# Order of the first stage, and finer waits, in a decoder block on eight cores

**Trace summary.** The page is one execution under the profiler, slowest core; times in us unless marked ns, Lnnn a source line. Parts: engine busy times, 40 slices in busy tenths (PEclk is TensorE's granted clock), DMA queues, the critical chain, the costliest instruction groups (busy, mean ns, idle before and its releaser), DMA issues.

```text
span 2334.2 us, 34001 instructions; the slowest of 8 cores (2330.0 to 2334.2 us)
## 1 busy us (share of the span) xinstructions
PE 2248.4 (96%) x12118; PEld 1067.1 (46%) x12118; DVE 1029.9 (44%) x1558; ACT 659.0 (28%) x1126; POOL 571.0 (24%) x630
## 2 busy tenths in 40 slices
PE   6999899889999999999999999999999999999997
PEld 3544444444555444444444444444444444444443
DVE  5558788787998211111232331322322312324535
ACT  5446455666777210100112000000000000002433
POOL 0220000110776211111143122022021121124665
PEclk9999999999999999999999999999999999999998
DMA  9643142323041444343483374334443334464503
GB/s 234 167 87 63 29 78 53 65 45 73 15 78 29 82 81 82 73 76 74 88 214 73 59 120 83 74 73 77 79 79 73 73 73 81 75 116 73 91 10 136
DMA packets 33797, 192.60 MB, mean 83 GB/s; under 512 B 3681, under 2 KB 5089, under 8 KB 13665
## 3 DMA queue, kind: packets, MB, share of 16 engines
q0 software_dynamic: 23360, 154.94, 36.8%
q1 hardware_dynamic: 9554, 34.18, 4.4%
q10 hardware_dynamic: 720, 1.31, 0.2%
HBM read 336.96 MB, written 8.39 MB: 148 GB/s over the span
## 4 chain that ended last, share of the span: by engine, by line
PE 86%; DVE 6%; ACT 3%; issue 3%; POOL 1%; DMA 0%; DVEq 0%; SPq 0%; ACTq 0%; POOLq 0%
PE pb L605 52%; PE pb L998 13%; PE pb L613 12%; PE pb L790 2%; DVE arena L1447 1%; ACT arena L1125 1%; DVE arena L1539 1%; DVE arena L1412 1%; DVE arena L1555 1%; PE pair L710 1%; PE pb L1021 1%; DVE arena L1467 1%; PE pb L650 1%; PE pair L714 0%; PE pb L724 0%
## 5 line engine op out<-in xcount | busy, mean ns | idle before, releaser
L605 PE MATMUL pb<-arena 128*128 128x512 bf16 x5632 | 1222.7, 379 | 3.2 <-DVEq L556 2.2
L605 PEld LDWEIGHTS pb<-arena 128*128 128x128 bf16 x5632 | 550.9, 98 | 669.0 <-issue 6.7
L613 PE MATMUL pb<-arena 128*128 128x512 bf16 (+1 forms) x1760 | 396.6, 380 | 0.0
L998 PE MATMUL pb<-arena 128*128 128x512 bf16 x1408 | 305.0, 379 | 6.7 <-DVE arena L1731 6.7
L1333 ACT ACTIVATE arena<-pb 128x512 f32<-128x512 f32 x88 | 52.5, 599 | 787.4 <-DVE pb L1710 787.4
L1693 DVE TENSOR_TENSOR arena<-pb,arena 128x512 f32<-128x512 f32 x224 | 154.8, 691 | 226.5 <-PE pb L998 152.0
L613 PEld LDWEIGHTS pb<-arena 128*128 128x128 bf16 x1760 | 166.8, 99 | 190.6 <-issue 11.0
L998 PEld LDWEIGHTS pb<-arena 128*128 128x128 bf16 x1408 | 137.3, 98 | 174.6 <-issue 10.1
L1710 DVE TENSOR_TENSOR pb<-pb,arena 128x512 f32<-128x512 f32 x120 | 83.9, 700 | 284.4 <-PE pb L605 270.0
L1447 DVE SCALAR_TENSOR_TENSOR arena<-arena 128x1024 f32<-128x1024 f32 x132 | 172.2, 1304 | 27.6 <-ACT arena L1109 18.1
L1731 DVE TENSOR_TENSOR arena<-pb,arena 128x512 bf16<-128x512 f32 x88 | 60.9, 692 | 244.3 <-PE pb L605 244.3
(11 more groups left out here) (222 smaller groups left out, 1917.5 us busy)
## 6 DMA issues: line engine op xcount, KB each, us to landing
arena<-w_in POOLq DMA_DIRECT2D x52, 1024.0 KB, 9.3
arena<-w_gate POOLq DMA_DIRECT2D x22, 1024.0 KB, 8.9
arena<-w_up POOLq DMA_DIRECT2D x22, 1024.0 KB, 9.0
arena<-w_down POOLq DMA_DIRECT2D x20, 1024.0 KB, 9.0
arena<-xr SPq DMA_DIRECT2D x8, 1024.0 KB, 13.7
arena<-xpr SPq DMA_DIRECT2D x8, 1024.0 KB, 11.9
arena<-w_ssd_br POOLq DMA_DIRECT2D x8, 1024.0 KB, 8.7
arena<-w_o POOLq DMA_DIRECT2D x8, 1024.0 KB, 13.4
```

The costliest lines, as they stand in the source:

```text
L605: ins = e.matmul(out=bk[:, 0:MW], lhsT=wb[:, k, cb * 128:(cb + 1) * 128], rhs=src[:, k, tg * MW:(tg + 1) * MW], start=(k == 0), stop=(k == ...
L613: ins = e.matmul(out=bk[:, 0:b - a], lhsT=wb[:, k, cb * 128:(cb + 1) * 128], rhs=src[:, k, a:b], start=(k == 0), stop=(k == KC - 1))
L998: ins = e.matmul(out=bk[:, 0:MW], lhsT=wdn[cp][0][:, k, cb * 128:(cb + 1) * 128], rhs=ACTT[:, ring + k, tg * MW:(tg + 1) * MW], start=(k = ...
```

**Old kernel.**

| what | value |
|---|---|
| time, median of 3 runs | 2336.47 us (2334.06 to 2336.48) |
| the profiled execution: time, span | 2335.83 us, 2334.2 us |
| TensorE busy | 2248.4 us, 96% |
| VectorE, ScalarE, GpSimd busy | 44%, 28%, 24% |
| from 0 to 82 us (rows, v, k): TensorE busy | 16.28 + 41.23 us |
| from 82 to 180 us (q, vp, kp, dt, first convolution): TensorE busy | 94.27 of 98 us |
| from 230 to 580 us: TensorE busy | 326.4 of 350 us |
| TensorE waits for a paux bank (values, transposes of outputs and states, exponents) | 3.8 + 2.7 + 3.2 + 2.9 + 1.5 = 14.1 us |
| TensorE waits for ScalarE's exps ahead of the scores | 10.5 us in 10 waits |

**Computes.**

```python
u = rmsnorm(h, g_mix)
q, k, v, z, xbc, dt_raw, g_a, g_s = split(u @ w_in)      # 1024 256 256 2048 3072 32 2048 2048
attn = sliding_window_sink_attention(rope(q), rope(k), v, sinks)   # window 128, banded 128-blocks
out_a = attn @ w_attn_br
xs, bm, cm = split(silu(causal_depthwise_conv(xbc, conv_w, conv_b)))   # 4 taps
dt = softplus(dt_raw + dt_bias)
y = ssd_chunked(xs, dt, -exp(a_log), bm, cm) + d_skip * xs
out_s = rmsnorm(y * silu(z), g_ssd) @ w_ssd_br
h = h + (sigmoid(g_a) * out_a + sigmoid(g_s) * out_s) @ w_o
f = rmsnorm(h, g_ffn)
h = h + (silu(f @ w_gate) * (f @ w_up)) @ w_down
h = h + sigmoid(rmsnorm(h, g_ple) @ w_ple_gate) * (p @ w_ple_proj)
return rmsnorm(h, g_final)
```

**Change tried.** The first ticks are reordered to eight v products, then the four k products, then q. Rows 0 to 7 are prepared two tiles ahead of their transposes, and row 1 before the first tick; rows 8 to 15 are prepared one tick ahead of theirs (they were prepared with the transposes of the row before). VectorE copies both transposed halves. Both angle tables and both sines stand ahead of row 0 and row 1; the tables are spread at tick 8. Row 0 is loaded on ScalarE's queue, the first weight chunk is requested at once, the second when row 5 has landed, the next two at tick 8. The exponents of the decay have a ring of their own (lrb, on a bank of the states). The three remaining taps of a block run as two and one, in different ticks, and each silu one block later. The first wo product waits for the merge of its own half where there was a barrier; the first down product waits for its own half of the last up product.

```diff
@@ -455,7 +456,8 @@
         stb = Banks(pb[3:4], s_st, {"dve": s_st_dve})
-        trb = Banks(pb[3:6], s_tr, {"act": s_tr_act, "dve": s_tr_dve})
+        trb = Banks(pb[3:6], s_tr, {"dve": s_tr_dve})
+        lrb = Banks(pb[3:4], s_lrp, {"dve": s_lrp_dve})
         prb = Banks([pair], s_pair, {"act": s_pair_act})
...
@@ -480,10 +482,13 @@
 
-        QKV = ([("v", ti, 0) for ti in range(4)] + [("k", 0, 0), ("k", 1, 0)] + [("v", ti, 0) for ti in range(4, NT)] + [("k", 0, 1), ("k", 1, 1)]
+        QKV = ([("v", ti, 0) for ti in range(NT)] + [("k", b, tg) for tg in range(NG) for b in range(2)]
                + q_units(0) + [("vp", 0, 0), ("kp", 0, 0), ("kp", 1, 0)] + q_units(1) + q_units(2) + q_units(3) + [("dt", 0, 0)])
         ROWS = list(range(NT)) + [NJ - 1] + list(range(NT, NJ - 1))
-        TURN_AT = {0: 0, 1: 1, 2: 2, 3: 3, 5: 4, 6: 5, 7: 6, 8: 7, 13: 8, 18: 9, 20: 10, 22: 11, 24: 12, 26: 13, 28: 14, 30: 15}
+        TURN_AT = {t: t for t in range(NT)}
+        TURN_AT.update({13: 8, 18: 9, 20: 10, 22: 11, 24: 12, 26: 13, 28: 14, 30: 15})
+        ROWS_AT = {t: t + 2 for t in range(NT - 2)}
+        ROWS_AT.update({12: 8, 17: 9, 19: 10, 21: 11, 23: 12, 25: 13, 27: 14, 29: 15})
         LASTP = ROWS.index(NJ - 1)
...
@@ -662,7 +667,7 @@
                     for h in range(2):
-                        bk = claim(trb, ("u", i, h), "act" if h == 0 else "dve").bitcast(BF16)
+                        bk = claim(trb, ("u", i, h), "dve").bitcast(BF16)
                         if h == 0:
...
@@ -748,10 +752,12 @@
                     e.wait_ge(s_arep, i + 1)
-                    bk = claim(paux, ("lr", i), "dve")
+                    if i == 0:
+                        e.wait_ge(s_st_dve, stb.given["dve"])
+                    bk = claim(lrb, ("lr", i), "dve")
                     for c in range(4):
                         ins = e.matmul(out=bk[:, c * 128:(c + 1) * 128], lhsT=arep[:, c, :], rhs=C("tri"), start=True, stop=True)
-                    ins.then_inc(s_paux, 1)
+                    ins.then_inc(s_lrp, 1)
 
...
@@ -840,10 +846,9 @@
                         turn(TURN_AT[t])
-                    if t == 0:
+                    if t == NT:
+                        e.wait_ge(s_cstb, 10)
                         trig_spread()
-                    if t == 4:
-                        e.wait_ge(s_cstb, 10)
                     if t < X0:
...
@@ -952,11 +958,13 @@
                         end_chunk(ci)
-                barrier(e, "pe", 2)
+                e.drain().then_inc(s_end["pe"], 1)
                 for pc in range(8):
...
                         for tg in range(NG):
+                            if pc == 0 and cb == 0:
+                                e.wait_ge(s_mg, 8 * 2 * NG - NG + tg + 1)
                             proj(("wo", pc * 2 + cb, tg), "dve", wo, cb, KC, MG, tg)
...
@@ -990,9 +998,10 @@
                             if cp not in wdn:
                                 wdn[cp] = chunk(("down", gi, cp), "w_down", ch0, ch0 + gch, cp * 512, (cp + 1) * 512)
-                            e.wait_ge(s_acc_dve, acc.freed(("up", gi, gch // 2 - 1, 1, NG - 1)))
                             for cb in range(4):
                                 for tg in tgs:
+                                    if cp == 0 and cb == 0:
+                                        e.wait_ge(s_acc_dve, acc.freed(("up", gi, gch // 2 - 1, 1, tg)))
                                     bk = claim(acc, ("down", gi, cp * 4 + cb, tg), "dve")
                                     for k in range(gch):
...
@@ -1036,7 +1045,6 @@
                 e.dma_start(out=g1, in_=gmix_d.unsqueeze(0)).then_inc(s_gb, 16)
-                load_rows(0)
                 for r in range(4):
...
@@ -1077,12 +1085,6 @@
 
-                def turned_copy(i):
-
-                    key = ("u", i, 0)
-                    e.wait_ge(s_tr, trb.filled(key))
-                    e.activation(out=turned(i, 0), in_=trb.bank(key).bitcast(BF16).rearrange("p (k l) -> p k l", k=8), func=AF.Copy).then_inc(s_tr_act, 1)
-
                 def rope_copy(u, ncols):
...
@@ -1191,6 +1193,7 @@
 
+                e.dma_start(out=xrow[0], in_=xr_d[0]).then_inc(s_xl[0], 16)
                 e.wait_ge(s_cst, 16)
...
@@ -1198,21 +1201,16 @@
                     e.activation(out=gB[:, j * 512:(j + 1) * 512], in_=pacc.bank(key)[:, 0:512], func=AF.Copy).then_inc(s_pacc_act, 1)
                 row_rstd(0)
+                sines(cos4, sin4)
+                row_rstd(1)
                 open_v = None
                 for t in range(NTK):
                     what, a, b = TICKS[t]
-                    if t in TURN_AT:
-                        i = TURN_AT[t]
-                        if i == 0:
-                            turned_copy(0)
-                            sines(cos4, sin4)
-                        if i + 1 < NJ:
-                            row_rstd(i + 1)
-                        if i > 0:
-                            turned_copy(i)
                     if open_v is not None:
                         vcopy(open_v, open_v[1] + 1 if open_v[0] == "v" else 0)
                     open_v = (what, a, b) if what in ("v", "vp") else None
+                    if t in ROWS_AT:
+                        row_rstd(ROWS_AT[t])
                     if what in ("q", "k"):
                         rope_copy((what, a, b), MW)
...
@@ -1413,9 +1411,10 @@
 
-                    key = ("u", i, 1)
-                    e.wait_ge(s_tr, trb.filled(key))
-                    e.tensor_copy(out=turned(i, 1), in_=trb.bank(key).bitcast(BF16).rearrange("p (k l) -> p k l", k=8)).then_inc(s_tr_dve, 1)
+                    for h in range(2):
+                        key = ("u", i, h)
+                        e.wait_ge(s_tr, trb.filled(key))
+                        e.tensor_copy(out=turned(i, h), in_=trb.bank(key).bitcast(BF16).rearrange("p (k l) -> p k l", k=8)).then_inc(s_tr_dve, 1)
 
...
@@ -1439,11 +1438,11 @@
 
-                def taps(n):
+                def taps(n, j0, j1):
                     blk = CONVB[n][1]
...
                     e.wait_ge(s_tap, n + 1)
-                    for j in range(1, 4):
+                    for j in range(j0, j1):
                         ins = e.scalar_tensor_tensor(out=cacc[s], in0=pre[s][:, j:j + TK], scalar=C("convw", blk * 4 + j, blk * 4 + j + 1), in1=cacc[s], op0=ALU.mult, op1=ALU.add)
...
@@ -1503,13 +1502,13 @@
                     key = ("lr", i)
-                    ps = paux.bank(key)
-                    e.wait_ge(s_paux, paux.filled(key))
+                    ps = lrb.bank(key)
+                    e.wait_ge(s_lrp, lrb.filled(key))
                     chain(e.tensor_copy(out=sp1, in_=ps))
...
                     step_free = e.tensor_copy(out=sp2, in_=spx)
-                    step_free.then_inc(s_paux_dve, 1)
-                    e.wait_ge(s_paux_dve, paux.freed(key))
+                    step_free.then_inc(s_lrp_dve, 1)
+                    e.wait_ge(s_lrp_dve, lrb.freed(key))
                     if i >= 1:
...
@@ -1559,10 +1558,10 @@
                 angles(trig, sin4, 0.0)
+                angles(trig, cos4, math.pi / 2.0)
                 e.wait_ge(s_csc, 16)
...
                 u_rows(0)
-                angles(trig, cos4, math.pi / 2.0)
                 for dst, src in ((rotmb, CS("rotm")), (quadb, C("quad")), (dhi, C("dcol")), (maskb[0], CS("amask")), (maskb[1], CS("amask0"))):
...
@@ -1572,17 +1571,17 @@
                 e.tensor_scalar(out=aneg, in0=aneg, scalar1=-1.0, scalar2=None, op0=ALU.mult).then_inc(s_cstb, 1)
+                u_rows(1)
                 open_rope = None
...
                         turned_kept(TURN_AT[t])
-                        if t == 0:
-                            trig_kept()
-                        if TURN_AT[t] + 1 < NJ:
-                            u_rows(TURN_AT[t] + 1)
-                        if TURN_AT[t] == LASTP + 1:
-                            e.wait_ge(s_tr_act, trb.freed(("u", LASTP, 0)))
+                    if t == NT - 1:
+                        trig_kept()
+                    if t in ROWS_AT:
+                        u_rows(ROWS_AT[t])
+                        if ROWS_AT[t] == LASTP + 2:
                             e.wait_ge(s_tr_dve, trb.freed(("u", LASTP, 1)))
...
@@ -1640,9 +1639,14 @@
                         maxima(SC_TICK[t])
                     if what == "x" and b == NG - 1:
-                        taps(a)
+                        taps(a, 1, 3)
+                    if what == "x" and b == 0:
                         if a >= 1:
-                            silu(a - 1)
+                            taps(a - 1, 3, 4)
+                        if a >= 2:
+                            silu(a - 2)
+                taps(NCB - 1, 3, 4)
+                silu(NCB - 2)
                 silu(NCB - 1)
                 e.drain().then_inc(s_end["dve"], 1)
...
@@ -1814,14 +1818,13 @@
                 e.memset(Vt[:, :, :, 64:65], 1.0).then_inc(s_vone, 1)
-                e.wait_ge(s_xl[0], 16)
                 send()
```

(14 more changed lines are left out.)

**After the run.** New time over old: 1.005, so close to no change.

The changed kernel takes 2347.94 us against 2336.48 us, ratio 1.005 (95% interval 1.0033 to 1.0068): slower by 0.5%, about 11.5 us.

A forecast was written before the change was run, and what follows sets the result against it. TensorE, busy for 96% of the span, was taken to bound the kernel, so only waits count: 2336.5 - 8.9 - 11 + 21 = 2337.6, with no change likeliest at 2337 us, range 2325 to 2350.

The forecast's parts named there:

- taps that cure nothing: Convolution stage: ScalarE's order holds the banks, only some 3 of 14.1 us come back, 2346 us; chance of slower 0.34.
- this step: Among the q products: rows 8 to 15, prepared one tick ahead, make TensorE wait, together about 21 us added.
- the start itself should be even ... I give it 0, give or take 4: Start: rows leave lockstep, but both sines precede row 0 and VectorE copies both halves; 0 us, give or take 4.
- both sines: Start: both sines now stand ahead of row 0, counted within the start's 0 us, give or take 4.
- 3.9 us a tile: Start: VectorE, copying both halves, needs 3.9 us for each tile.
- The gain in the convolution stage: Convolution stage: 11 us of TensorE's 14.1 us of waits for PSUM banks of one two-bank ring are removed.
- a shorter burst of VectorE: Convolution stage: splitting the taps halves the VectorE burst that hands banks back late; part of the 11 us.
- the exponents' ring: Convolution stage: the exponents leave the two-bank ring whose banks they held; part of the 11 us.
- The finer waits: Down and output products: each first product waits only for its own half, removing 6.7 + 2.2 = 8.9 us.

The follow-up runs named there:

- the later parts alone: The kernel before with only split taps, the exponents' own ring and the finer waits at wo and down, first stage as before: ratio 0.9886 (2309.09 and 2310.65 us).

**Why the prediction was right in part, and where it was wrong.**

The change reorders the first stage (v, then k, then q, rows prepared two tiles ahead at first and one tick ahead among the q products), splits the three taps, gives the exponents their own PSUM ring and makes two waits finer. The forecast was no change, 2337 us in 2325 to 2350; measured were 2347.9 us against 2336.5. The time is in the range, near its slow end, and the likeliest outcome did not come: the kernel is 0.5% slower. The forecast had a way to a time close to this one, 2346 us, but by another cause, taps that cure nothing; that cause did not act, so the closeness of this figure is luck.

**The main cause of the loss is that rows 8 to 15 are prepared one tick ahead of their transposes.** With those rows alone put back to two ticks ahead the changed kernel took 2324.5 us, 23.5 us less and 0.5% faster than the kernel before; the stretch from the first q product to the first convolution product fell from 98.3 to 73.4 us, what it was before. The prediction had this step right, at about 21 us: seven waits of 2.2 us and one of nearly 5, from a chain of 5.7 us against a product of 3.6. Measured were seven of 2.1 us and one of 4.6, 19.3 us in sum. What it left out, taking time to move only where TensorE stands still, is TensorE's clock: busy time rose by 5.9 us to 79.0, with the granted clock of the stretch at 0.95 in place of 1.00. It was 0.79 for 16 us behind the wait of 4.6 us and 0.85 in the last 11 us, where two products took 5.0 and 5.1 us in place of 3.45; in the 46 us between, it was 1.00 in spite of four waits of 2.1 us. In this trace, then, the recurring short waits alone did not lower the clock; why it fell again in the last 11 us is not shown.

**The step that failed is "the start itself should be even ... I give it 0, give or take 4".** It cost 11.1 us. Two terms were put at nothing. One is the loads: the positions landed at 17.3 us where they had landed at 11.15, with row 0 now on ScalarE's queue and the first weight chunk requested at once. With these two alone back in their old order the positions were there at 10.6, the first q product came 6.7 us earlier and the kernel took 2342.4 us, 5.5 less; which of the two did it was not taken apart. The other is the second angle table, which now stands ahead of row 0 in VectorE's order and adds 5.0 us there. The prediction named "both sines" ahead of row 0 instead; in the trace ScalarE had the statistics of row 0 done at 18.3 us, before either sine, and row 0 still began only at 27.8, behind the table. But taking the table away does not give its time back: with the old loads and without the table's work row 0 began 3.5 us earlier, the first q product only 0.1 us. The trace of that run shows row 1 behind both sines, row 2 waiting for its load, and a product at half the clock in its place, so the last 4.4 us of the start are explained only in part. The prediction also reckoned 3.9 us a tile; the trace has 4.5 (rows begun at 42.89 and, two tiles on, 51.82).

**The gain in the convolution stage was too small in the forecast, and given in part to the wrong cause.** It was put at 11 us, partly for a shorter burst of VectorE and partly for the exponents' ring; it was 14.7 us. With the ring and the finer waits but whole taps the stage took 611.2 us, no better than the 607.5 before; with the taps split too, 589.6. The ring alone only moved the wait, from its bank to the scores, which then waited 18.2 us for the exps in place of 10.5. Of the 21.6 us that splitting the taps took off, 11.6 were waits; the other 10.0 were busy time of TensorE, at a granted clock of 1.00 in place of 0.98, a term that the forecast did not have. That ScalarE's order holds the banks and the taps are no cure, as the slower case of the forecast had it, is refuted. Split taps without the ring were not measured.

**The finer waits were sized right**: 8.9 us forecast, and the stretch from the merge on is 9.1 us shorter.

In sum: 21 forecast and 24.9 measured among the q products, 0 and 11.1 at the start, -11 and -14.7 in the convolution stage, -8.9 and -9.1 behind it. The start is the term that turned "no change" into slower; the other errors, +3.9 and -3.7, cancelled. The fastest kernel measured has the later parts alone, at a ratio of 0.9886 (2309.1 and 2310.7 us); the reordered first stage, even with rows 8 to 15 two ticks ahead, is about 15 us slower than that.

**What to carry to other kernels.**

In a pipeline laid out as ticks, count the lead of a preparation in what the preparing engine must finish first, not in ticks: a chain of 5.8 us behind ScalarE's copy of the last product needs more than one product of 3.5 us as cover, and one tick of lead was worth 24 us over eight rows. The small loads that the first chain needs should not share the start with large ones that nobody needs yet. And a wait taken away shows its worth only when the next in line is gone too, so try parts together and apart: the exponents' ring was worth nothing without the split taps (the convolution stage took 611.2 us with it and 607.5 us without), and what it adds to them was not measured.

**What the runs showed of the hardware.**

Waits of TensorE can cost more than their length, and not each does. Among the q products of the changed kernel TensorE stood still for 4.6 us once and for 2.1 us seven times. Behind the wait of 4.6 us the granted clock was 0.79 for 16 us; over the next 46 us, with four waits of 2.1 us, it was 1.00; in the last 11 us it was 0.85. Single products took 5.0 us in place of 3.45. With rows 8 to 15 two ticks ahead the same stretch had one wait of 0.3 us and a granted clock of 1.00 throughout. From the chain of waits of the changed kernel, start and length:

```profile
128.53 5.04 PE pb L618 x16
140.60 3.47 PE pb L618 x16
...
182.58 5.14 PE pb L618 x16
```

Here the clock goes between its two levels, 2.4 and 1.2 GHz, within a product: from 128.5 to 133.4 us the granted clock was 0.69. In the kernel with the old loads and one angle table less, a v product took 3.54 us where 1.91 is usual, at a granted clock of 0.52, the lower level nearly throughout; it stood behind a wait of 2.0 us. The first v product of the changed kernel took 3.46 us too, but the rows give a granted clock of 1.00 for it, so its length is not explained. The Trainium skill tells of these two levels in "TensorE: Matmul & The Clock Gate", Part 1; the trace agrees with the two.

Four loads of 36 KB each took 10.6 us to land in place of 6.8 when a row of 1 MB on a second queue and a weight chunk on a third were asked for at the same time, and the 448 KB behind them 14.3 in place of 7.0; with both put back it was 6.2 and 6.9. The Trainium skill says, in "DMA: Bandwidth & Descriptors", section "Queues, rings and completion order", that each DMA engine goes round the queues that have work for it, a packet at a time. The landings agree with that: other queues slow a small load that was issued in time.
